# A wait on GpSimd before the modulation loads of a two-layer hybrid trunk's third step

## The edit

In the third step, between its last copies and the issue of modulation pieces 4 to 7, GpSimd waits until both blocks of unit 6's x have landed (`x_buf` gives the buffer, the semaphore of its loads and the value that they reach). All else is as before.

```diff
             if g == 1:
                 po.wait_ge(s_g0, 2)
+            if g == 2:
+
+                for i in range(2):
+                    po.wait_ge(*x_buf(units[6], i)[1:])
             if 1 <= g <= 3:
                 for pc in range(4 * g - 4, 4 * g):
                     load_ada1(pc)
```

## What the kernel has to compute

```python
def reference(x, c, w_ada, b_ada, norm_gain, w_in, q_gain, k_gain, sink, w_s, b_s, w_out):
    cond = jax.nn.silu(c)
    for l in range(DEPTH):                       # DEPTH = 2
        ada = cond @ w_ada[l] + b_ada[l]         # the modulation: 1024 -> 3 * 1024
        shift, scale, gate = jnp.split(ada, 3, axis=-1)
        h = _rms(x) * norm_gain[l]
        h = h * (1.0 + scale[:, None, :]) + shift[:, None, :]
        proj = h @ w_in[l]                       # 1024 -> 2816
        q, k, v, g_attn, u, v_gm, g_gm = jnp.split(proj, splits, axis=-1)
        attn = _windowed_gqa(...)                # +-128 tokens, 8 heads, 2 key heads
        gm = _chunked_gmlp(u, v_gm, w_s[l], b_s[l])
        y = jnp.concatenate([attn * jax.nn.silu(g_attn), gm * jax.nn.silu(g_gm)], axis=-1)
        x = x + gate[:, None, :] * (y @ w_out[l])
    return x
```

## Where the time went without the edit

| | us |
|---|---|
| median of 3 runs (lowest, highest) | 662.78 (660.98, 664.5) |
| profiled execution, its time and the slowest core's span | 664.6 and 663.6 (cores 656.0 to 663.6) |
| PE busy / DVE / ACT / POOL | 90% / 65% / 61% / 20% |
| chain that ended last: PE, DMA | 76%, 11% |
| of it, load `sb_xres<-xin` and store `x<-sb_xres` | 5% and 4% |
| store `x<-sb_xres` by SyncE, issue to landing (median of 18) | 4.8 |
| load `sb_xres<-xin` by SyncE, issue to landing (median of 12) | 6.7 |
| load `sb_WB<-ada` by GpSimd, issue to landing (median of 12) | 12.6 |
| first projections of the third to sixth step, in the chain and the timeline | at 135.14, 172.82, 216.70, 253.38 |

### One profiled run, no edit

How to read it: one execution, slowest core, us unless ns; L and a number is a source line. 1 busy time by engine, 2 the same in 40 slices (tenths; PEclk the granted TensorE clock), 3 DMA queues, 4 the chain that set the end, 5 groups by cost and what they waited for, 6 DMA issues and landing times.

```text
span 663.6 us, 14237 instructions; the slowest of 8 cores (656.0 to 663.6 us)
## 1 busy us (share of the span) xinstructions
PE 598.8 (90%) x4829; PEld 418.6 (63%) x4829; DVE 430.3 (65%) x769; ACT 401.9 (61%) x762; POOL 129.9 (20%) x162
## 2 busy tenths in 40 slices
PE   0069789999589999999999998999999999999996
PEld 0058466476356777676767666676767676767662
DVE  0186164856538677777677865858585858585856
ACT  1226666557166567676677756758585858575661
POOL 6025000404004030202021223111111111111110
PEclk9999889999989999999999999999999999999999
DMA  8999998794927739323332986532323232312002
GB/s 130 208 200 164 199 196 151 158 180 52 216 52 143 144 96 159 126 67 96 81 83 77 191 176 112 147 92 68 92 68 92 70 88 73 93 36 79 5 29 96
DMA packets 45443, 76.06 MB, mean 115 GB/s; under 512 B 30516, under 2 KB 30644, under 8 KB 43452
## 3 DMA queue, kind: packets, MB, share of 16 engines
q0 software_dynamic: 6624, 31.98, 29.3%
q1 hardware_dynamic: 38748, 43.16, 23.1%
HBM read 79.07 MB, written 17.83 MB: 146 GB/s over the span
## 4 chain that ended last, share of the span: by engine, by line
PE 76%; DMA 11%; DVE 4%; issue 3%; ACT 3%; SPq 1%; POOL 0%; DVEq 0%; ACTq 0%; POOLq 0%
PE ps L416 31%; PE ps L496 15%; PE ps L427 8%; PE ps L463 6%; PE ps L479 6%; DMA sb_xres<-xin 5%; DMA x<-sb_xres 4%; DMA sb_xres<-x 2%; PE ps L385 2%; PE ps L402 2%; PE ps L440 1%; PE ps L448 1%; PE ps L436 1%; ACT sb_xr L766 1%; DVE sb_hT L1088 1%
## 5 line engine op out<-in xcount | busy, mean ns | idle before, releaser
L416 PE MATMUL ps<-sb_hT,sb_WA 128*128 128x256 bf16 x1920 | 222.8, 274 | 2.5 <-ACT sb_sg L787 2.3
L416 PEld LDWEIGHTS ps<-sb_hT,sb_WA 128*128 128x128 bf16 x1920 | 187.6, 98 | 28.4 <-issue 3.3
L844 ACT ACTIVATE sb_PT<-ps 128x512 bf16<-128x512 f32 x204 | 114.9, 588 | 21.1 <-PE ps L463 20.5
L1487 POOL COPY sb_Kz<-sb_Kn 64x1536 bf16<-64x1536 bf16 (+1 forms) x40 | 55.9, 1398 | 211.8 <-DVE sb_Kn L1102 209.2
L1499 POOL TENSOR_TENSOR sb_rden<-sb_rden,sb_sg 128x512 f32<-128x512 f32 x34 | 39.2, 1154 | 237.7 <-ACT sb_rden L853 237.5
L463 PE MATMUL ps<-sb_Qz,sb_Kz 128*128 128x256 bf16 x408 | 69.8, 274 | 11.8 <-ACT sb_PT L844 11.3
L496 PE MATMUL ps<-sb_Wout,sb_yTa 128*128 128x512 bf16 x272 | 69.8, 379 | 5.1 <-DVE sb_vn L1134 2.9
L496 PE MATMUL ps<-sb_Wout,sb_yTm 128*128 128x512 bf16 x272 | 69.8, 379 | 0.0
L427 PE MATMUL ps<-sb_WA,sb_hT 128*128 128x512 bf16 x272 | 65.7, 385 | 0.0
L1178 DVE TENSOR_TENSOR sb_yTa<-ps,sb_rden 64x512 bf16<-64x512 f32 x68 | 46.7, 686 | 23.5 <-POOL sb_rden L1499 22.8
L1190 DVE TENSOR_TENSOR ps<-ps,sb_gate_bc 128x512 f32<-128x512 f32 x68 | 47.2, 694 | 20.1 <-PE ps L496 20.0
(11 more groups left out here) (114 smaller groups left out, 731.9 us busy)
## 6 DMA issues: line engine op xcount, KB each, us to landing
x<-sb_xres SPq DMA_DIRECT2D x18, 512.0 KB, 4.8
sb_xres<-x SPq DMA_DIRECT2D x17, 512.0 KB, 4.2
out<-sb_xres SPq DMA_DIRECT2D x16, 512.0 KB, 2.7
sb_WB<-ada POOLq DMA_DIRECT2D x12, 512.0 KB, 12.6
sb_xres<-xin SPq DMA_DIRECT2D x12, 512.0 KB, 6.7
sb_Wout<-w_out POOLq DMA_DIRECT2D x4, 1024.0 KB, 38.2
sb_xres<-xin POOLq DMA_DIRECT2D x6, 512.0 KB, 58.7
sb_Wout<-ada POOLq DMA_DIRECT2D x4, 512.0 KB, 26.0
```

The costliest lines, as they stand in the source:

```text
L416: m = nc.tensor.matmul(pj[:, jj * 256:(jj + 1) * 256], lhsT=W[:, kc, c0:c0 + 128], rhs=H[:, kc, :], start=(kc == 0), stop=(kc == 7))
L844: nc.scalar.activation(out=PT[kv * 3 + r][:], in_=ps[3 + t % 2][:], func=AF.Exp).then_inc(s_pt, 1)
L1487: nc.gpsimd.tensor_copy(out=Kz[kv][half, :, c:c + n.w], in_=bass.AP(tensor=v.tensor, offset=v.offset, ap=[list(v.ap[0]), [0, 6], list(v.ap ...
```

## A guess before measuring

The prediction took the store and load of x to bound the fourth step's start, delayed by GpSimd's modulation loads. Removing 7.3 us and adding 1.3 gave -6.0 us, all on TensorE's path: 656.8 us, between 654 and 661.5.

## Timing with the edit

The edit saved 1.6% of the run time.

The changed kernel took 651.16 us (median; 650.0 to 652.12) beside 661.88 us for the kernel before on the same chip: a ratio of 0.984, with an interval of 0.982 to 0.986, or 10.7 us. The forecast was 656.8 us, between 654 and 661.5.

What follows compares the result with a forecast made beforehand.

Steps and rivals of the forecast that it cites:

- The DMA is the path at the start of the fourth step: Fourth step's start: the chain is the store (13.95 us) and load of x behind it (8.97 us); holding four loads frees it.
- the 4.8 us that I took: Store of the second pair's second block: forecast about 4.8 us after the change, by the page's medians, where it took 13.95.
- my 6.7: Load of x behind that store: forecast 6.7 us after the change, by the page's medians, where it took 8.97.
- my 172: Start of the fourth step: x forecast complete near 172 us in place of 183, just as the step begins.
- 7.3 us are lost there: Fourth step, 44.0 us long beside 36.7 for the next: 7.3 us lost, all of it removed by the change.
- TensorE waits 6.6 us: Fourth step: TensorE waits 6.62 us for ScalarE's exponentials, held back by x; the 7.3 us include the lower clock afterwards.
- The held loads arrive late for TensorE, 1 us: Fourth step: modulation loads leave at 172 to 174 us, take about 11.6 us, and cost TensorE 1 us of waiting.
- GpSimd's own work 0.3 us: Behind GpSimd's added wait: its own work, delayed by that wait, was counted as 0.3 us of added time.
- the sum of 1.3 us: Costs added by the change: 1 us of waiting for the held loads and 0.3 us for GpSimd's own work.
- 184.6 as I had it: Fourth step: first product needing the held loads forecast at about 184.6 us, 11.8 us after the step's first projection.
- On the other side, 666 us: Strongest opposing case: loads leave at 175 us, take 20.6, TensorE waits 11 us, time 666 us; chance of slower 0.05.

## Review

### Why the direction was right and the size wrong

The main cause, shown: in the kernel before, GpSimd's four modulation loads of the third step took DMA service from the store and the loads by which x gets into its ring. With each of these loads cut to an eighth of its bytes (the rest left out of layer 1's modulation) and left exactly where it stood, the kernel took 650.1 us beside 660.7 before, the same gain as the change, which took 651.2 beside 661.9. Between the K projections (L385) of the third and the fourth step, a distance called the stretch below, both kernels need about 35 us where the one before needed 45.6. "x complete" below is the start of ScalarE's second square of unit 6, and a piece is what one of GpSimd's modulation loads brings.

- *The DMA is the path at the start of the fourth step, and the change clears it.* Right. The path was the store of the second pair's second block and the load of x behind it. On the slowest cores the store went from 13.95 to 6.20 us and the load from 8.97 to 4.34. The store stayed above the 4.8 us that I took, the load came below my 6.7, and x was complete at 169.3 us, not 172. The gain owed something to luck here: x costs nothing up to 25.2 us after the third step's K projection, as shown below. It came at 23.1 to 24.8 us; my 172 is 26.1 us on the core that I read, and would have left about 1 us of the loss.

- *7.3 us are lost there, since the fourth step is 44.0 us long and the fifth 36.7.* This is the step that failed; the loss was 10.8 us on the mean of the cores, and 12.0 on the core that I read. The mechanism was the right one, and this term was too small for two reasons. First, the fifth step is the wrong measure. It does more: its modulation pieces belong to the gate, and their products take 1.75 us each time, where those of the fourth take 0.78. Twice 0.97 us is 1.9, so the fourth step needs 34.8 us. It took 43.7 (172.82 to 216.54 us, both in the timeline; I had subtracted 172.82 of the timeline from 216.70 of the chain, which makes 43.9, and written 44.0), so 8.9 were lost. Second, I looked for the loss only behind the step's start, and that start was late itself: TensorE had stood 2.88 us in the third step for VectorE's modulation behind unit 5's DMA transposes, which the same loads had held back:

```profile
167.49 1.11 DVE L1088 TENSOR_SCALAR sb_hT<-sb_hT,sb_Gc,sb_adacol 128x256 bf16<-128x256 bf16 x4 [4.02 <-DMA sb_hT<-sb_xr]
169.35 1.02 PE L496 MATMUL ps<-sb_Wout,sb_yTa 128*128 128x512 bf16 x4 [2.88 <-DVE sb_vn L1134]
```

 8.9 and 2.9 make 11.8 of the 12.0 us that this core had lost. These are two places where TensorE stood, not two causes. What set the end was x: an earlier TensorE would have waited longer for it. Three of the eight cores did not have the wait in the third step and lost 10.0 to 10.3 us all the same, and with the pieces held only until the transposes had landed no core had it, yet 5.1 to 8.1 us were lost, as x was still late.

- *TensorE waits 6.6 us, and the lower clock after the wait is in the 7.3.* The wait is right, but on the core that I read the clock cost nothing. Windows of the kernel before, core 5 (length, busy us and instructions of PE, PEld, DVE, ACT, POOL, then granted clock, DMA share, GB/s), and its timeline:

```profile
178.00:184.80 6.80, 0.23 (x3) 0.00 (x0) 0.00 (x0) 2.88 (x6) 0.00 (x0) 0.75 0.77 213
184.80:188.90 4.10, 3.77 (x18) 2.46 (x18) 1.06 (x2) 3.89 (x8) 1.15 (x1) 0.58 0.00 0
```

```profile
183.07 1.06 ACT L766 ACTIVATE sb_xr<-sb_xres 128x1024 bf16<-128x1024 f32 x1 [3.17 <-DMA sb_xres<-xin]
...
185.22 3.39 PE L416 MATMUL ps<-sb_hT,sb_WA 128*128 128x256 bf16 x16
...
188.22 1.09 ACT L787 ACTIVATE sb_sg<-ps 128x512 bf16<-128x512 f32 x2
...
188.96 1.91 PE L416 MATMUL ps<-sb_hT,sb_WA 128*128 128x256 bf16 x16 [0.35 <-ACT sb_sg L787]
```

 After the wait the granted clock is 0.58 over the next 4.1 us, mostly the lower level of 1.2 GHz, and sixteen matmuls of the projection take 3.39 us where sixteen take 1.91 at the upper one. But TensorE is through with them 0.35 us before its next projection has its bank. ScalarE has its own work to make up, two exponentials, the inverse, a table load and the gate; it is busy 3.89 of these 4.1 us, and the chain of waits runs over it. So 5.9 us from x complete (183.07) to 188.96 are ScalarE's, and they set the time after the wait. On the eight cores of the kernel before the K projection follows x by 9.6 to 10.3 us, so the lower clock cost 0 to 0.7 us. That is also why x has almost no slack: ScalarE does not overtake, and over the kernels before and after and four variants, x complete by 25.2 us after the third step's K projection cost nothing and every microsecond beyond it cost at least one. When half of the pieces' bytes were left in the way, x came 3.5 to 6.9 us beyond that point, and the kernel took 656.5 us.

- *The held loads arrive late for TensorE, 1 us, and GpSimd's own work 0.3 us.* Right in kind, and the sum of 1.3 us was too high. On the slowest core the first piece left at 169.8 us, and the second, issued at 170.43, landed 12.0 us later. TensorE had stood for it 1.88 us; it wanted it at 180.7 and not at 184.6 as I had it, since its step began earlier too. With the low clock behind that wait (0.65 from 182.6 to 187.0 us) the stretch from this core's fourth K projection to its fifth is 3.7 us longer. But five of the eight cores waited for nothing, and the mean cost was 0.7 us. With GpSimd waiting for the second block's store alone the pieces left about 4 us earlier, no core waited for them, and the kernel took 649.4 us beside 660.7.

- *On the other side, 666 us.* It needed loads of 20.6 us that leave at 175. They left at 166.4 to 170.8; the first three took 7 to 12 us by the median of each core, and the fourth 13.9 to 17.4.

Which transfer matters was told apart by two runs. With the pieces held only until the transposes had landed, the store took 5.7 us and the second block's load 10.3; with two of the four pieces in the way from the start, the store took 13.3 and the load 4.5. The stretch was near 40.5 us in both: each delay is about half of the loss.

The Trainium skill states on the page DMA: Bandwidth & Descriptors, section Issuing engines are not separate DMA queues, that DMAs started by different engines run on the same 16 DMA engines and interleave. The traces agree that SyncE's queue and GpSimd's are not apart: the same load of 512 KB took 4.2 us when it was issued 0.5 us ahead of the pieces, and 10.3 us among them. On the same page of the Trainium skill, section Queues, rings and completion order, it says that a DMA engine takes turns between its queues packet by packet. With the pieces held only until the transposes had landed, the trace of one core agrees for the time in which both queues run (109 packets of GpSimd's beside 111 of SyncE's in 4 us), but not for the 3.5 us before, when GpSimd's 140 packets ran alone while the load of x stood issued. Why it stood is open. Whether time is also lost in the memory that all eight cores read at that moment is not settled here; no run changed the cores one by one.

The sum, done again with what was measured: -10.8 us in the stretch that was cleared and +0.7 us for late pieces make -10.1, beside 10.7 measured between the medians. The rest is of the size by which the start-up of the two profiled executions differed (0.8 us).

### What to carry to other kernels

A prefetch that is not urgent costs time when it is issued ahead of a short transfer on the critical path. It is enough to issue it behind that transfer: here holding back four loads by 7 to 12 us was worth 10.7 us, and issuing them right after the last urgent load was at least as good, since nothing then came late for them. To size such a loss, measure the step against one that does the same work, between two marks that enclose every consumer of the delayed transfers, and do it on all cores; a single visible wait of TensorE, and the step that looks alike, came out 3.5 us short.

### What the hardware showed that was not expected

- Who came first was worth six microseconds. A 512 KB load of x issued 0.5 us ahead of four loads of pieces took 4.2 us, as quick as with nothing behind it (4.3); issued 3.3 us behind the first of them it took 10.3 us. It was not that overlap did no harm: the pieces' packets began 2.1 us or more after their issue, and only 34 of them, 0.14 MB, ran before that load had landed, beside 351, 1.31 MB, in the other case.
- DMA transposes suffer too. Unit 5's, issued 1.9 and 0.6 us ahead of the first piece, landed a median 6.7 us after issue in the kernel before (core 5) and 4.1 us after the change (core 3). Unit 6's now run beside the pieces and take 12.5 us on core 3, at no cost, as nothing waits for them there.
- The lateness of x passed to TensorE at a rate of one to one or more, though TensorE waited behind ScalarE's exponentials for only 6.3 to 8.0 us of the 10.0 to 12.0 that were lost. The rest was time in which TensorE ran at ScalarE's pace, or at the lower clock, or had already stood a step earlier.
